# One encoder step on eight cores: head chunks, a third projection bank, quarter-wide level and sample products, joined squares

## What was changed

In words:

- The first weight and the frames of the own block arrive in five parts (chunks 1, 1, 2, 2, 2) in place of four; the frames go through the scalar engine's DMA queue, beside the weights on the sync engine's, and a small activation runs ahead of the first split.
- Until the unit GK 0 1 the projection has three banks in turn, the third being `psZ`; the order of some tiles within a group is changed.
- Work beside a unit (`beside`) stays ahead of the unit only for the early weight groups and the first three blocks; otherwise it runs in the unit's middle.
- Band scores: two matmuls of 320 columns for each of the two query parts, in place of 512 and 128.
- Levels 0 to 5 of the two prompt tiles: four matmuls of 32 keys by their own queries, each in its own quarter of the output's partitions, in place of one with all 128 keys. They are masked into `Aq`, and copied into `At` in turns 6 and 7.
- Sample values and outputs: head h goes to the quarter h of the partitions, and heads alternate.
- Squares of the output projection's result are added on DVE (7 additions), and one matmul with ones sums them over partitions, in place of 8 accumulating ones.
- The loads of `v`, `g`, the second half of `bias`, and the first `feed` weights wait for points within `mix`; their first splits move from turns 3 and 4 to 6 and 7. New states are taken 12 pieces later.

```diff
@@ -109,8 +109,8 @@
 
-    units = [(GG, 0, t) for t in range(3)] + [(GC, 0, e) for e in range(H)] + [(GQ, 0, t) for t in (2, 0, 1)]
-    units += [(GV, 0, t) for t in (0, 2, 1)] + [(GB, 0, t) for t in (0, 2, 1)] + [(GK, 0, t) for t in (2, 0, 1)]
+    units = [(GG, 0, t) for t in range(3)] + [(GC, 0, e) for e in range(H)] + [(GQ, 0, t) for t in (0, 2, 1)]
+    units += [(GV, 0, t) for t in (0, 2, 1)] + [(GB, 0, t) for t in (0, 2, 1)] + [(GK, 0, t) for t in (0, 2, 1)]
     units += [(GF, 0, e) for e in range(H)]
...
@@ -169,6 +169,8 @@
     HEAD = 3
+    head_parts = [slice(0, 1), slice(1, 2), slice(2, 4), slice(4, 6), slice(6, 8)]
+    NH = len(head_parts)
     START = 11
...
@@ -275,7 +278,10 @@
     full = [n for n in range(3, NU) if n not in fold_of]
-    bank_of = {0: "Z", 1: "W", 2: "T"} | {n: i % 2 for i, n in enumerate(full)} | {n: "W" for n in folded_[1:]}
+    three = [n for n in full if n <= at[GK, 0, 1]]
+    bank_of = {0: "Z", 1: "W", 2: "T"} | {n: (0, 1, "Z")[(i - len(three)) % 3] for i, n in enumerate(three)}
+    bank_of |= {n: i % 2 for i, n in enumerate(full[len(three):])} | {n: "W" for n in folded_[1:]}
+    last_in_z = max(n for n in bank_of if bank_of[n] == "Z")
     last_in_bank = {n: max((k for k in range(n) if bank_of[k] == bank_of[n]), default=None) for n in range(NU)}
...
@@ -454,12 +459,7 @@
                 sp.dma_start(early["rf"][:, :, :], scratch["c"][1].rearrange("h p t -> p h t")).then_inc(loaded["f"], 16)
-                for t in range(2):
-                    sp.dma_start(early["bias"][:, t, :, :], a["bias"][:, t, :, :]).then_inc(loaded[f"bias{t}"], 16)
-                for z in ("v", "g"):
-                    sp.dma_start(early[z][:, 0:2, :], scratch[z][0:OWN, :].rearrange("(t p) n -> p t n", p=P)
-                                 ).then_inc(loaded["v"], 16)
-                    sp.dma_start(early[z][0:NEW, 2, :], scratch[z][OWN:C0, :]).then_inc(loaded["v"], 16)
+                sp.dma_start(early["bias"][:, 0, :, :], a["bias"][:, 0, :, :]).then_inc(loaded["bias0"], 16)
         for i in range(NO):
...
@@ -611,12 +613,22 @@
 
+        def load_x(j):
+            s = head_parts[j]
+            act.dma_start(xst[0][:, s, 0:C0], a["x0"][:, s, :]).then_inc(x0_loaded[j], 16)
+
+        for j in range(3):
+            load_x(j)
+        act.wait_ge(init, 2)
+        nc.scalar.activation(lexp[:, :], mhalf[:, 0:H], ACT.Copy)
         act.wait_ge(gcol_loaded, 16)
-        for j in range(4):
+        for j in range(NH):
             split_x(0, j)
+            if j + 3 < NH:
+                load_x(j + 3)
             split_w(0, j)
             act.wait_ge(xhi_ready, j + 1)
-            k = slice(2 * j, 2 * j + 2)
+            k = head_parts[j]
             nc.scalar.activation(xs[:, k, 0, :], xhi[0][:, k, OWN:C0].bitcast(F32), ACT.Copy).then_inc(xs_high, 1)
...
@@ -996,6 +1007,8 @@
                     pe.wait_ge(u_ready, i)
+                else:
+                    wait_evacuated(pe, last_in_z)
                 for h in range(2):
...
@@ -1067,11 +1080,11 @@
                         pe.wait_ge(xs_low, j + 1)
-                    for kk in (2 * j, 2 * j + 1):
+                    for kk in range(KD)[part]:
                         for p, (xa, wa) in terms(t):
                             last = product(t, 3 * kk + p, xa[0][:, kk, t * P:t * P + r], wa[0][:, kk, :],
                                            kk == 0 and p == 0, kk == KD - 1 and p == 2)
-                    if j == 3:
+                    if j == NH - 1:
                         last.then_inc(unit_done, 1)
...
@@ -1086,7 +1099,7 @@
                 fresh = u == min(n for n in range(NU) if units[n][1] == b)
-                early = (first or fresh) and u > HEAD
+                early = u > HEAD and (first and u < at[GV, 0, 0] or fresh and b <= 2)
                 if early:
...
@@ -1290,10 +1304,22 @@
     def _(sp):
+        sp.wait_ge(a_ready, 4)
+        for z in ("v", "g"):
+            sp.dma_start(early[z][:, 0:2, :], scratch[z][0:OWN, :].rearrange("(t p) n -> p t n", p=P)
+                         ).then_inc(loaded["v"], 16)
+        sp.dma_start(early["v"][0:NEW, 2, :], scratch["v"][OWN:C0, :]).then_inc(loaded["v"], 16)
+        for h in range(H):
+            sp.dma_start(early["g"][h * NEW:(h + 1) * NEW, 2, 0:P], scratch["g"][OWN:C0, h * P:(h + 1) * P]
+                         ).then_inc(loaded["v"], 16)
+        sp.wait_ge(z_ready, 3)
+        sp.dma_start(bias[:, 1, :, :], a["bias"][:, 1, :, :]).then_inc(loaded["bias1"], 16)
+        sp.wait_ge(z_ready, 4)
         sp.wait_ge(*over["pe"])
         sp.dma_start(Ss[:, :, :], a["state"].rearrange("h k v -> k h v")).then_inc(loaded["s"], 16)
         after(sp, "act", "dve", "pool")
         for i in range(ring.early):
+            sp.wait_ge(z_ready, 5 + i)
             sp.dma_start(ring.wst[i][:, :, :, :], a["w_ff"][i]).then_inc(ring.loaded[i], 16)
...
@@ -1355,9 +1386,9 @@
             take_turned(turn - 1)
-            if turn in (3, 4):
-                ring.split_act(act, 2 * (turn - 3))
-                ring.split_act(act, 2 * (turn - 3) + 1)
+            if turn in (6, 7):
+                ring.split_act(act, 2 * (turn - 6))
+                ring.split_act(act, 2 * (turn - 6) + 1)
             if turn == LEVELS - 1:
...
@@ -1397,6 +1428,16 @@
             r = r_of(t)
+            if t < 2:
+                if i == 0:
+                    dst, src = Aq[t][:, :, :], level_out(0, t)[:, :, 0:NEW]
+                    mask = flat(masks[:, 5:7, :]).unsqueeze(1).to_broadcast([P, H, NEW])
+                else:
+                    m, nb = 1 << (i - 1), NEW >> i
+                    dst = right(Aq[t][:, :, :], i)
+                    src = level_out(i, t)[:, :, 0:NEW // 2].rearrange("p h (b t) -> p h b t", t=m)
+                    mask = masks[:, i - 1:i, :].rearrange("p a (b t) -> p a b t", t=m).to_broadcast([P, H, nb, m])
+                return nc.vector.copy_predicated(dst, mask.bitcast(I32), src)
             if i == 0:
...
@@ -1431,9 +1478,12 @@
                 dve.wait_ge(e_ready, j - 2)
-            w = width(j)
-            b = bias[:, bands[j - FIRST][0], bands[j - FIRST][1], :] if j >= FIRST else bias_s[:, :]
-            nc.vector.tensor_tensor_reduce(out=ub[j % 2][:, 0:w], in0=flat(psZ[:, :, :])[:, 0:w], in1=b, scale=-1.0,
+            if j >= FIRST:
+                half = lambda ap: ap.rearrange("p (i w) -> p i w", i=2)
+                b, z, dst = half(bias[:, bands[j - FIRST][0], bands[j - FIRST][1], :]), psZ[:, :, 0:BW // 2], half(ub[j % 2][:, :])
+            else:
+                b, z, dst = bias_s[:, :], flat(psZ[:, :, :])[:, 0:SK], ub[j % 2][:, 0:SK]
+            nc.vector.tensor_tensor_reduce(out=dst, in0=z, in1=b, scale=-1.0,
                                            scalar=3.0e38, op0=ALU.add, op1=ALU.min, accum_out=nmx[j % 2][:, :]
...
@@ -1451,7 +1501,14 @@
             if n == 0:
-                dve.wait_ge(loaded["v"], 64)
+                dve.wait_ge(loaded["v"], 112)
+                for h in range(H):
+                    s = quarter(h)
+                    last = nc.vector.scalar_tensor_tensor(out=mixed[2][0:NEW, 2 * WH + h * P:2 * WH + (h + 1) * P],
+                                                          in0=psA[2][s, 0, :], scalar=rs[s, 2, 0:1], in1=g[s, 2, 0:P],
+                                                          op0=ALU.mult, op1=ALU.mult)
+                last.then_inc(mixed_c, 1)
+                return
             for h in range(H):
...
@@ -1489,8 +1546,10 @@
                 dve.wait_ge(av_done, 2)
-                nc.vector.tensor_copy(mixed[2][0:NEW, 0:2 * WH].rearrange("p (a h d) -> p a h d", a=2, d=DH), psO[0:NEW, :, :, :]
-                                      ).then_inc(o_out, 1)
+                for h in range(H):
+                    dst = mixed[2][0:NEW, 0:2 * WH].rearrange("p (a h d) -> p a h d", a=2, d=DH)[:, :, h, :]
+                    last = nc.vector.tensor_copy(dst, psO[quarter(h), :, 0, :])
+                last.then_inc(o_out, 1)
             if turn == 3:
...
@@ -1501,6 +1560,8 @@
                 take_all(turn)
+            if turn in (6, 7):
+                place_quarters(turn - 6)
             if turn == 2:
...
@@ -1533,11 +1594,11 @@
                 t, h = bands[j - FIRST]
-                for x0 in range(0, BW, 512):
-                    x1 = min(BW, x0 + 512)
+                for i in range(2):
+                    x0 = t * P + i * BW // 2
                     for z, first in ((qhi, True), (qlo, False)):
-                        last = nc.tensor.matmul(flat(psZ[:, :, :])[:, x0:x1], z[:, h, t * P:(t + 1) * P],
-                                                KTB[:, h, t * P + x0:t * P + x1], start=first, stop=not first)
+                        last = nc.tensor.matmul(psZ[:, i, 0:BW // 2], z[:, h, t * P:(t + 1) * P],
+                                                KTB[:, h, x0:x0 + BW // 2], start=first, stop=not first)
             else:
...
@@ -1554,7 +1615,9 @@
```

(108 more changed lines are left out.)

36 lines of the change are left out of this document (19 added, 17 removed).

## The computation

```python
def project(xn, w_in, ...):                    # xn = rmsnorm(x); D_MODEL 1024 -> 10 column groups
    p = jnp.einsum('btd,de->bte', xn, w_in)
    qa, ka, va, qb, kb, vb, qc, fc, ic, gc = jnp.split(p, SPLITS, axis=-1)   # QK-norm on qa, ka, qb, kb
def stick_breaking_block(q, k, v, q_pos, k_pos):
    z = jnp.einsum('bqhd,bkhd->bhqk', q, k) / math.sqrt(D_HEAD)
    mask = k_pos[None, :] < q_pos[:, None]
    log_1m = jnp.where(mask, -jax.nn.softplus(z), 0.0)
    later = lax.cumsum(log_1m, axis=3, reverse=True) - log_1m
    w = jnp.where(mask, jnp.exp(jax.nn.log_sigmoid(z) + later), 0.0)
    return jnp.einsum('bhqk,bkhd->bqhd', w, v)
# B: softmax(q k^T / 8 + bias) v over the own chunk of 64 and the 8 before (band of 640 keys per 128 queries)
# C: A = q k^T with decay exp(G_i - G_j), causal; o = A v + (q exp(G)) S; S_new = exp(G_last) S + k_dec^T v
def merge_and_ffn(x, oa, ob, oc, gc, ...):
    oc = rmsnorm(oc, onorm_c).reshape(B, T, W_C) * jax.nn.silu(gc)
    h = x + jnp.einsum('bte,ed->btd', jnp.concatenate([oa, ob, oc], -1), w_o)
    u = jax.nn.relu(jnp.einsum('btd,df->btf', rmsnorm(h, norm_ffn), w_up))
    return h + jnp.einsum('btf,fd->btd', u * u, w_down)
```

## Baseline

| | us |
|---|---|
| median of 3 runs | 758.55 (757.84 to 837.92) |
| the profiled execution | 755.99 |
| span of its slowest core (core 3), the page's | 754.2 |
| spans of the 8 cores | 747.8 to 754.2 |
| PE busy on core 3 | 727.5 (96%) |
| PEld, DVE, ACT, POOL busy | 653.4, 417.8, 330.8, 104.9 |
| DMA | 92.44 MB, mean 123 GB/s |

### Its profile

One profiled execution on the slowest core, in us unless ns is written; L12 is line 12 of the kernel. 1 busy time (PEld: TensorE's weight loads), 2 busy tenths in 40 slices (PEclk: granted clock), 3 DMA queues, 4 the chain that ended last, 5 costly groups with the idle time before them and its releaser, 6 DMA issues.

```text
span 754.2 us, 12945 instructions; the slowest of 8 cores (747.8 to 754.2 us)
## 1 busy us (share of the span) xinstructions
PE 727.5 (96%) x5136; PEld 653.4 (87%) x5136; DVE 417.8 (55%) x834; ACT 330.8 (44%) x629; POOL 104.9 (14%) x159
## 2 busy tenths in 40 slices
PE   6898989999899999999999999999999999999998
PEld 4776769888798887979889798788999999999998
DVE  4557564454827363635637367667567666654351
ACT  5734644333444343443335144445456556543321
POOL 0001121332212212213222212100100000000000
PEclk8999999999999999999999999999999999999999
DMA  8945821305030303012020036901355555456550
GB/s 247 328 170 169 253 83 62 130 15 196 1 109 4 112 1 94 20 48 66 1 84 1 2 119 186 346 8 55 115 180 185 174 196 190 168 184 200 197 188 15
DMA packets 34812, 92.44 MB, mean 123 GB/s; under 512 B 3296, under 2 KB 19552, under 8 KB 29760
## 3 DMA queue, kind: packets, MB, share of 16 engines
q1 hardware_dynamic: 29712, 85.18, 34.8%
q10 hardware_dynamic: 5040, 6.43, 2.4%
HBM read 83.59 MB, written 8.01 MB: 121 GB/s over the span
## 4 chain that ended last, share of the span: by engine, by line
PE 80%; DVE 2%; issue 2%; ACT 1%; POOL 0%; ACTq 0%; DVEq 0%; POOLq 0%
PE p_psP L293 24%; PE m_psZ L1927 13%; PE m_psW L1927 13%; PE p_psP L1104 11%; PE p_psO L1025 2%; PE p_psW L1013 2%; PE p_psZ L1001 2%; PE p_psS L977 2%; PE m_psA L1582 1%; PE m_psO L1610 1%; PE p_psT L962 1%; PE p_psK L989 1%; DVE p_wlo L736 1%; PE m_psZ L1539 1%; PE m_psW L1597 1%
## 5 line engine op out<-in xcount | busy, mean ns | idle before, releaser
L293 PE MATMUL p_psP<-p_whi,p_xhi 128*128 128x512 f32 x320 | 128.9, 403 | 1.1 <-DVE p_ob L819 1.1
L293 PE MATMUL p_psP<-p_whi,p_xlo 128*128 128x512 f32 x320 | 126.2, 394 | 0.0
L293 PE MATMUL p_psP<-p_wlo,p_xhi 128*128 128x512 f32 x320 | 125.8, 393 | 0.0
L92 ACT ACTIVATE r_whi<-r_wst 128x1024 fp32r<-128x1024 f32 x72 | 73.9, 1049 | 47.9 <-DMA r_wst<-in_w_ff 47.9
L1104 PE MATMUL p_psP<-p_xhi,p_whi 128*128 128x256 f32 (+1 forms) x288 | 86.1, 299 | 6.3 <-DVE p_ob L787 3.0
L99 DVE TENSOR_TENSOR r_wlo<-r_wst,r_whi 128x1024 fp32r<-128x1024 f32 x72 | 85.9, 1219 | 0.0
L1104 PE MATMUL p_psP<-p_xhi,p_wlo 128*128 128x256 f32 (+1 forms) x288 | 83.5, 290 | 0.0
L1104 PE MATMUL p_psP<-p_xlo,p_whi 128*128 128x256 f32 (+1 forms) x288 | 82.9, 288 | 0.0
L293 PEld LDWEIGHTS p_psP<-p_whi,p_xhi 128*128 128x128 f32 x320 | 60.2, 188 | 15.2 <-DVE p_ob L819 1.6
L293 PEld LDWEIGHTS p_psP<-p_whi,p_xlo 128*128 128x128 f32 x320 | 60.1, 188 | 14.1
L293 PEld LDWEIGHTS p_psP<-p_wlo,p_xhi 128*128 128x128 f32 x320 | 60.3, 189 | 12.7
(11 more groups left out here) (310 smaller groups left out, 1776.6 us busy)
## 6 DMA issues: line engine op xcount, KB each, us to landing
r_wst<-in_w_ff SPq DMA_DIRECT2D x36, 1024.0 KB, 4.9
p_wst<-in_w_in SPq DMA_DIRECT2D x32, 512.0 KB, 10.3
p_nat<-in_np SPq DMA_DIRECT2D x14, 512.0 KB, 3.7
p_xst<-in_xp SPq DMA_DIRECT2D x14, 512.0 KB, 6.0
e_bias<-in_bias SPq DMA_DIRECT2D x2, 1280.0 KB, 12.2
scratch_b<-p_ob ACTq DMA_DIRECT2D x6, 256.0 KB, 2.2
e_kvB<-scratch_b SPq DMA_DIRECT2D x1, 1536.0 KB, 8.1
p_xst<-in_x SPq DMA_DIRECT2D x4, 288.0 KB, 8.2
```

Of the source, the lines that this page charges most:

```text
L92: self.nc.scalar.activation(self.whi[z][:, e, :, :], self.wst[z][:, e, :, :], ACT.Copy).then_inc(self.whi_ready, 1)
L293: return nc.tensor.matmul(bank(n)[0:rows(units[n]), :], lhs, rhs, start=start, stop=stop)
```

## Expected

PE was taken to bound the kernel almost everywhere. 14.8 us off PE less 2 for DVE gave 12.8, project 5.5; 758.55 - 12.8 - 5.5 gives 740.3, stated as 741 us, likely between 734 and 751.

## Measured

Run time went down by 2.8%.

The kernel takes 736.86 us (median of 4 runs, 736.30 to 737.69) against 758.43 us before (median of 4): the ratio is 0.9719, 95% interval 0.9700 to 0.9738. The profiled executions took 755.99 and 736.77 us, so the two traces differ by 19.2 us, and the medians by 21.6.

A forecast was written before the change was run, and what follows sets the result against it.

The forecast's parts named there:

- What bounds the kernel: Almost everywhere PE, busy 727.5 of 754.2 us; work leaving PE in mix leaves the time if DVE keeps up.
- The feared slower path: Mix: added DVE work and the chain of quarter copies hold up each turn, and later loads arrive late; 762 us.
- The levels: Mix, levels 0 to 5: a level falls from 2.30 to 1.75 us, level 0 saves about 0.7; 3.5 us.
- The sample's values: Mix: cache products of both units fall from 6.3 us to some 2.1 at the alternating products' rate; 4.2 us less.
- The sample's outputs: Mix: 3.2 us of PE work, half in the row with the state, should lose 1.8 us.
- The even band halves: Band scores: even halves give about 1 us.
- The squares: Squares of the output projection's result: sixteen records take 4.9 us, one product leaves 0.6; 4.3 us less.
- The discount for DVE: Off the 14.8 us of PE work: 2 us for turns that DVE or a chain then bounds, leaving 12.8.
- The head: Project: smaller first parts start PE some 3 us earlier, but only about 1 us comes through, behind the second weight's splits.
- The third bank: Project: removes most of the 3.0 us wait for a bank and part of others like it; 3 us.
- Work beside mid-unit: Project: work beside a unit, moved to its middle, gives about 1.5 us.

The follow-up runs named there:

- the four experiments with the 0.81: Changed kernel with mid-unit placement, narrow levels, quarter order or third bank undone, one each: 758.5, 763.63, 756.78, 756.94 us; some or all cores at 0.81 clock for about 162 us.

## Afterwards

### Why the prediction held, and which of its steps did not

The forecast was 741 us with a range of 734 to 751; 736.86 us was measured. Direction and place were right, and the total was near, but several terms were off, and their errors partly cancelled. The terms' sum of 18.3 us meets the 18.6 us by which the two traces differ on the median core more closely than its terms deserve.

- **What bounds the kernel.** That PE work taken out of the mix stage leaves the time was right, and it is the main cause of the outcome: from the first level to the MLP the median core went from 88.1 to 74.1 us, 14.0 of the gain, and with the levels' 128-key products put back alone the least disturbed cores took 81.3 us there. The feared slower path, DVE's added work holding up every turn and loads arriving late, for 762 us, did not come: PE waited for no load there. The prediction had 14.8 us of PE work less 2, so 12.8.
- **The levels were mis-sized.** The forecast for a level was 1.75 us from 2.30, and 3.5 us in all; a level took 0.94, and the group 6.1 us in place of 14.4 with level 0, so 8.3. It had priced 32-key products by the level 6 of the kernel before, whose products alternate between two quarters (0.70 us for 32 records, 22 ns each). With four quarters in turn a record costs 0.94 / 72 = 13 ns. With only the order changed, four products of one quarter in a row, the same level took 1.65 us. So from 2.30 to 1.65 comes from narrower products, and from 1.65 to 0.94 from neighbours in different quarters.
- **The sample's values** were sized right: 4.2 us forecast, and 3.2 to 0.91 us in each of two units, so 4.6. Here it is overlap alone: head by head, each in its own quarter, they took 3.2 us again. The Trainium skill, in "TensorE: Matmul & The Clock Gate", section "Part 3: Packing small matmuls — row/col tiling", says that products in different column groups of the array run at the same time, and gives 2.38 times for three of 32 columns by 512; the trace agrees in kind, with 3.5 times for four by 64. **The sample's outputs**, 1.8 forecast, went from 2.7 to 0.8 us.
- **The even band halves** gave nothing: a band unit's four score products begin 0.71 us ahead of the level that follows them in the kernel before, and 0.75 in the changed one. The two parts of 320 columns stream as many columns as 512 and 128, and take as long. The forecast of 1 us had no row behind it.
- **The squares** were right as PE work, 4.3 forecast and 4.9 to 0.7 us, and over-sized as time: the stretch that held six of the eight products lost 3.4 us, and the last stretch, where PE now waits 0.6 us for the additions, grew by 0.5. This rests on the two traces; they were not put back alone, and neither were the sample's outputs and the band halves.
- **The discount for DVE** was too small, and DVE is only part of it: 2 us forecast, 3.9 lost. On core 0, which kept the full clock, PE was busy 17.9 us less from the first level to the MLP (86.7 to 68.8) and idle 2.6 us more, so 15.3 came off; five other cores fell to 1.2 GHz for 3.4 us there, and the median is 14.0. Of the added idle time 1.5 us is one wait, for DVE's scaling of the sample's weights `wb`, and between 0.8 and 3.0 us, by core, are waits for which the trace shows no releaser. With the 128-key products put back these were at the 0.5 us of before; what makes them is not shown. The idle time is what is left when PE work goes: with the same products issued quarter by quarter, some 8.5 us more of busy PE, it shrank to 1.3 us. The page "TensorEngine Tiling (Array Packing)" of the Trainium skill, section "PSUM Bottleneck", warns of this, that tiling speeds up TensorE but not the evacuation. The trace bears this out only in small part: PE's waits for copies of results into `mixed` are 0.2 to 0.6 us in all, and the two kinds of wait that grew most are no evacuations.
- **The head** was forecast at 1 us, and no gain is seen. With the head put back alone, four parts on one queue, the kernel took 736.88 us (735.0 to 742.6, against 736.86). The step that failed was small: PE starts its first product 1.5 us earlier on the median core, but the fourth unit needs the second weight's splits, and starts at 28.35 us against 28.23 before.
- **The third bank** was forecast at 3 us, from a wait of 3.0 us on the slowest core that was 1.2 to 3.9 over the eight (median 2.0). With two banks put back alone, the product that spreads the norm of block 2, a mark near 148 us, came 2.8 us later on the median of six cores, which differ by 6 us among themselves. But the same change put the sample's query tile between the two others, which the prediction passed over: DVE then finishes the last tile's copies late, and PE waits 4.5 us for them. With that order alone put back the wait was 2.4 us, the mark came 2.15 us earlier, and the kernel took 734.03 us, 2.8 less, though by timed runs alone the two are not clearly apart. By the medians the two effects cancel: the mark stands at 147.9 us in both kernels.
- **Work beside mid-unit** was mis-sized at 1.5 us: it gave 5.1. With it alone put back, the stretch from block 2 to the last projection product returned to 316.3 to 316.8 us from 311.35, and 316.5 was its length before. The waits ahead of the transposes add up to 4.8 us there, and 0.6 is left. The prediction did not list the small waits behind its two largest; that sum was in the trace.

Together: 3 + 1.5 + 1 forecast for the projection against 5.1 measured, all of it mid-unit, so that 5.5 and 5.1 are close by luck; 12.8 for the rest against 13.5. On the median core the spans differ by 18.6 us, where the medians of the timed runs differ by 21.6; the profiled execution before was 2.4 us under its median, and that is most of the rest.

### To carry to other kernels

When small products have outputs of 32 partitions, place them in different quarters of the output's partitions and issue them in turn: the order of the loops was worth as much here as the narrower shape. Where PE has many short waits for inputs that arrive a little late, move the work that waits behind some products of the running unit, and add the small waits up before pricing it. When a change gives an engine room to run ahead (a third bank), look at which chain it meets next, here DVE's order of tiles, because that is where the gain goes.

### What the runs showed that I had not expected

A 32-key product's cost depends on its neighbours: 23 ns a record with four of one quarter in a row, 13 ns with the quarters in turn, for the same instructions and data. Values of 64 columns show it more: 3.2 us a unit head by head, and 0.91 in turn.

The head's first products run at half clock on some cores and not on others, in one run. In the changed kernel they start at 9.69 us on core 2 after a wait of 3.7 us, 0.43 us apart until about 14 us and 0.23 apart from then on; in the kernel before, on core 3, from 10.57 after 4.8 us, 0.43 apart until about 15.5. But on core 0 of the changed kernel they start at 6.09 us, right behind PE's first work, and on core 4 at 7.06 after a wait of 1.1 us, and both are 0.23 apart at once.

A wait can go with a loss beyond itself. Around the end of the new 4.5 us wait near 71 us all eight cores of the changed kernel fell from 2.4 to 1.2 GHz, for 3.4 to 6.8 us; in the kernel before, which waits 0.8 us there, none did. In mix the same happens on some cores. In the stretch 470 to 530 us (columns: PE, PEld, DVE, ACT and POOL busy, the granted clock, DMA) the changed kernel's cores 0 and 3 have

```profile
470.00:530.00 60.00, 56.04 (x898) 51.70 (x898) 45.00 (x115) 33.99 (x85) 3.21 (x7) 1.00 0.50 168
470.00:530.00 60.00, 56.31 (x907) 51.48 (x902) 43.58 (x115) 33.07 (x84) 3.34 (x9) 0.97 0.47 154
```

and the kernel before has a clock of 1.00 there on every core. Core 0 takes 72.8 us from level 0 to the MLP, with 4.0 us of idle time; core 3, which fell to 1.2 GHz for 3.4 us right behind the wait for `wb`, takes 73.9, with 3.7. Five of the eight cores show 0.97. The idle time as a whole does not decide it: cores 2 and 5 were idle for 5.8 and 5.0 us and kept the full clock. With the quarters one after another, and 1.3 us of idle time, all have 1.00.

The gain may not hold on every chip. On the chip of the four experiments with the 0.81, the kernel before took 757.9 us (median of 19 runs) and had no core under 0.97 of the clock on average in 16 of them. All 34 runs of the four variants of the changed kernel had 2 to 8 such cores, at about 0.95 in most, and their medians were 756.8 to 763.6 us: no gain, or a loss. The changed kernel itself was not run on that chip, so what it would take there is open.
